# Splitting every second of the unsplit weight chunks in the last up projection of a two-layer trunk

## The diff under test

Only chunk 2 of the steps f = 0, 2, 4, 6, 8, 10 stays whole; chunk 2 of the steps 1, 3, 5, 7, 9 is split as the others are. `SPLIT` and `SPLITS_BEFORE` are worked out from `WHOLE`, so the ring of halves, the order of the splits and what each load waits for follow from it.

```diff
-WHOLE = frozenset([C_UP1 + 4 * f + WHOLE_I for f in range(PAIRS // 2)] +
+WHOLE_EVERY = 2
+WHOLE = frozenset([C_UP1 + 4 * f + WHOLE_I for f in range(0, PAIRS // 2, WHOLE_EVERY)] +
                   [c + 4 + i for c in (C_Q, C_WO) for i in range(4)])
...
                 for i in range(4):
-                    if i == WHOLE_I:
+                    if i == WHOLE_I and f % WHOLE_EVERY == 0:
                         if f == 0:
                             pe.wait_ge(h1_gained, 2)
                         whole_chunk(C_UP1 + 4 * f + i, h1_t, 2 * i, UP_BANKS[f % 3], i == 0, i == 3)
```

## The computation

```python
D_MODEL = 1024; SEQ = 512; DEPTH = 2; D_FF = 2816; CONV_WIDTH = 3   # float32

def conv_glu_ffn(h, w_up, conv_w, conv_b, w_down):
    a = h @ w_up                       # (512, 1024) @ (1024, 5632)
    c = depthwise_causal_conv(a, conv_w) + conv_b
    g, val = jnp.split(c, 2, axis=-1)
    return (jax.nn.silu(g) * val) @ w_down

for i in range(DEPTH):
    hn = rms_norm(h, mix_norm[i])
    h = h + (sgu_mixer(hn, ...) if i % 2 == 0 else swa_mixer(hn, ...))
    h = h + conv_glu_ffn(rms_norm(h, ffn_norm[i]), ffn_w_up[i], ffn_conv_w[i], ffn_conv_b[i], ffn_w_down[i])
```

## Baseline

| | before |
|---|---|
| median of 2 runs | 483.43 us (483.05 to 483.82) |
| the profiled execution | 484.09 us, span of its slowest core 482.0 us |
| spans of the eight cores | 479.7 to 482.0 us, granted clock 0.991 to 0.998 |
| busy over the span | PE 96%, DVE 79%, ACT 65%, POOL 42% |
| 400 to 450 us (in the last up projection), busy of each 10 us | PE 9.85 to 9.95, DVE 8.30 to 8.91, ACT 6.79 to 8.34, DMA share 0.97 to 1.00 |
| 450 to 460 us and 460 to 470 us (mostly the down projection) | PE 9.29 and 10.00, DVE 9.84 and 9.87, DMA share 1.00 and 0.70 |

### Profiler output for the unedited kernel

One profiled execution on the slowest core, in us unless ns is written; L12 is line 12 of the kernel. 1 busy time (PEld: TensorE's weight loads), 2 busy tenths in 40 slices (PEclk: granted clock), 3 DMA queues, 4 the chain that ended last, 5 costly groups with the idle time before them and its releaser, 6 DMA issues. The chain is left out here.

```text
span 482.0 us, 7911 instructions; the slowest of 8 cores (479.7 to 482.0 us)
## 1 busy us (share of the span) xinstructions
PE 464.3 (96%) x2828; PEld 387.9 (80%) x2828; DVE 381.7 (79%) x633; ACT 312.2 (65%) x551; POOL 201.2 (42%) x207
## 2 busy tenths in 40 slices
PE   8899999999999999999999999999989999999995
PEld 8889999999999999999999899974544445555552
DVE  3676669778478899999999976686875778888992
ACT  4745568776444888787777635457642877777970
POOL 0644500564142125555564721233110167777880
PEclk9899999999999999999999999999999999999999
DMA  8899997544697887766667686785443899999970
GB/s 224 288 293 320 217 291 242 184 134 133 192 330 222 269 258 234 231 215 218 218 208 210 199 260 207 229 240 157 146 156 111 276 328 322 324 330 324 336 267 23
DMA packets 34746, 112.89 MB, mean 234 GB/s; under 512 B 3657, under 2 KB 8185, under 8 KB 34707
## 3 DMA queue, kind: packets, MB, share of 16 engines
q1 hardware_dynamic: 32352, 110.30, 71.2%
q10 hardware_dynamic: 2227, 2.03, 2.3%
q0 software_dynamic: 128, 0.05, 0.0%
HBM read 110.92 MB, written 1.45 MB: 233 GB/s over the span
## 5 line engine op out<-in xcount | busy, mean ns | idle before, releaser
L845 DVE TENSOR_TENSOR w_l<-raw_a,w_h 128x1024 fp32r<-128x1024 f32 x127 | 157.1, 1256 | 31.1 <-ACT w_h L588 30.6
L1225 PE MATMUL ps<-hn_s,w_h 128*128 128x392 f32 x480 | 142.7, 366 | 0.3
L588 ACT ACTIVATE w_h<-raw_a 128x1024 fp32r<-128x1024 f32 x127 | 130.5, 1047 | 9.6 <-DMA raw_a<-stream 4.2
L1226 PE MATMUL ps<-hn_s,w_l 128*128 128x196 f32 x480 | 121.1, 252 | 0.0
L1226 PEld LDWEIGHTS ps<-hn_s,w_l 128*128 128x128 f32 x480 | 91.7, 191 | 0.0
L1225 PEld LDWEIGHTS ps<-hn_s,w_h 128*128 128x128 f32 x480 | 90.1, 188 | 1.7 <-issue 1.5
L1225 PE MATMUL ps<-act_s,w_h 128*128 128x392 f32 x304 | 89.2, 365 | 1.0 <-DVE w_l L845 0.6
L1226 PE MATMUL ps<-act_s,w_l 128*128 128x196 f32 x304 | 76.7, 252 | 0.0
L845 DVE TENSOR_TENSOR w_l<-raw_b,w_h 128x1024 fp32r<-128x1024 f32 x54 | 66.3, 1253 | 12.1 <-ACT w_h L588 12.1
L518 POOL TENSOR_TENSOR ff_p<-ff_c 128x196 f32<-128x196 f32 x22 | 35.2, 1599 | 57.3 <-ACT ff_c L688 57.3
L1225 PEld LDWEIGHTS ps<-act_s,w_h 128*128 128x128 f32 x304 | 57.1, 188 | 2.1 <-DVE w_l L845 1.1
(11 more groups left out here) (186 smaller groups left out, 796.0 us busy)
## 6 DMA issues: line engine op xcount, KB each, us to landing
raw_a<-stream SPq DMA_DIRECT2D x136, 512.0 KB, 6.6
raw_b<-stream SPq DMA_DIRECT2D x64, 512.0 KB, 5.8
mix_w<-ws_t SPq DMA_DIRECT2D x4, 528.0 KB, 7.7
mix_b<-b_s SPq DMA_DIRECT2D x4, 392.0 KB, 8.5
rel_lines<-line_sb ACTq DMA_DIRECT2D x1, 1138.5 KB, 14.5
h<-x_t SPq DMA_DIRECT2D x2, 520.0 KB, 5.7
bias<-rel_lines ACTq DMA_DIRECT2D x1, 845.2 KB
out<-h SPq DMA_DIRECT2D x2, 138.0 KB
```

What stands on the lines that cost most here:

```text
L588: act.activation(halves(c)[0], raw(c), ACT.Copy).then_inc(hi_split, 1)
L845: dve.tensor_tensor(halves(c)[1], raw(c), halves(c)[0].bitcast(F32), ALU.subtract)\
L1225: pe.matmul(both, stat_h, mov, start=start, stop=False)
L1226: return pe.matmul(both[:, 0], stat_l, mov_h, start=False, stop=stop)
```

## Timing with the edit

The edit cost 1.3% of the run time.

| | before | after |
|---|---|---|
| median | 483.85 us (6 runs, 483.05 to 484.54) | 490.18 us (7 runs, 489.88 to 490.42) |
| ratio | | 1.0131, 95% interval 1.0119 to 1.0144 |
| spans of the eight cores | 479.7 to 482.0 us | 485.3 to 488.7 us |
| from the first SiLU of the stage to the eleventh, core 0 | 386.32 to 450.45: 64.13 us | 385.64 to 455.76: 70.12 us |
| the same, core 4 | 386.03 to 450.18: 64.15 us | 386.17 to 456.28: 70.11 us |

In some executions, whatever the kernel, one die or both run 15 us or more longer at a lower granted clock, so every time and ratio here is of executions without that.

A forecast was written before the change was run, and what follows sets the result against it. The prediction took a loop through ScalarE and VectorE to bound the last up projection; five odd steps, each 0.3 to 0.5 us longer, add 1.5 to 2.5 us, giving 485.1 us, between 483.1 and 487.0.

The forecast's parts named there:

- a loop through ScalarE and VectorE: Last up projection: convolution's last tap, SiLU, scaled eviction and first high half pace the 6.42 us step, not TensorE.
- TensorE's saving of 0.4 us: Per newly split chunk TensorE gains about 0.4 us, 2 us in all, mostly turning into waiting.
- ScalarE's extra copy fits its wait ahead of the SiLU: Odd steps: one more copy of about 1.0 us falls into ScalarE's 1.59 us wait before the SiLU.
- VectorE's gap of 0.77 us was free for the fourth subtraction: Odd steps: the extra subtraction of 1.2 to 1.3 us fills VectorE's 0.77 us gap, leaving 0.5, perhaps 0.3 us.
- the sum of the prediction: Five odd steps of the last up projection, each 0.3 to 0.5 us longer: 1.5 to 2.5 us.
- The size of what VectorE's time costs by itself: VectorE's extra subtraction lengthens each odd step by 0.5 us, perhaps 0.3 where a short convolution wait goes too.
- a delay at the start of the down projection reaches the end: Down projection's start: the chain of waits comes from VectorE's subtraction, so the 1.5 to 2.5 us delay reaches the end.
- The other outcome it weighed, 2 us of TensorE's time coming back: Last up projection: TensorE or transfers pace the steps, VectorE's extra work fits its gaps; ending near 481.6 us; no chance given.

The follow-up runs named there:

- run 15: Not a label of a run: the words say that in some executions one die or both take 15 us or more longer, at a lower granted clock.

## Afterwards

### Why the prediction was wrong

The main cause: the change makes VectorE run four subtractions in an unbroken row in the steps 3, 5, 7 and 9, each with both inputs in SBUF, and during that row GpSimd doesn't get through the product of SiLU and values (its record is 4.44 us long in place of 1.03 us). GpSimd's first tap of the next convolution stands behind that product in its program, so VectorE's convolution waits 1.30 us for it, and a step, from one SiLU to the next, takes 7.8 us in place of 6.4. Odd steps are those whose chunk the change splits (1, 3, 5, 7, 9); the stage is the last up projection.

- **That the steps are paced by a loop through ScalarE and VectorE, not by TensorE: right, but the loop had a third engine.** With TensorE's part of the change alone the kernel was the same within 0.3% (ratio 1.0015, interval 0.9998 to 1.0033) and TensorE's saving of 0.4 us showed up as a wait of 0.39 us before the transposes. In the changed kernel TensorE's idle time in the stage rose from 0.5 to 8.3 us. (The saving itself: the prediction's figures, 1.88 less 1.38 us, give 0.5 us per chunk, and it took 0.4. TensorE was busy 1.84 us less in the stage, 0.37 us per chunk.) The transfers didn't pace the steps either: their share was 1.00 in the stage before, but on core 0 no engine waited for a load there. The third engine is GpSimd. In every step of the kernel before, VectorE's convolution waited for GpSimd's tap, by only 0.16 us; so GpSimd had no slack, and a delay of its tap had to lengthen the step.
- **That ScalarE's extra copy fits its wait ahead of the SiLU: right.** That wait is 0.64 us at the end of an even step of the changed kernel (1.59 us before, less the copy), and the even steps stayed at 6.42 us. With VectorE's extra operation alone, without ScalarE's copy, the loss was there in full (490.75 us).
- **That VectorE's gap of 0.77 us was free for the fourth subtraction, so that only 0.3 to 0.5 us per odd step would be left: this step failed.** GpSimd is in no term of that sum, and its product got through in that gap. In the changed kernel the five odd steps (core 0, from SiLU to SiLU) took 6.81, 7.78, 7.79, 7.88 and 7.78 us where one of before takes 6.41 to 6.42, together 6.0 us; the sum of the prediction had 1.5 to 2.5 us for them. In the first of the five VectorE's row still had a gap, of 0.24 us, and the product took 1.56 us. Three runs isolate the cause. One more VectorE operation of 1.22 us with both inputs in SBUF, added to the kernel before in the odd steps, gave 490.75 us (one execution; the kernel before had 484.2). With one of its inputs in PSUM, of the same 1.22 us and in the same place, it cost nothing that could be measured (ratio 1.0007, interval 0.9983 to 1.0031). And with the changed kernel's taps of the odd steps moved from the held-up GpSimd to ScalarE the kernel took 485.6 us, 1.0038 times the kernel before where the change alone gave 1.0131, though GpSimd's product still took 4.44 us. That leaves 0.4 us in each of the last four odd steps, which no run takes apart.
- **The size of what VectorE's time costs by itself: also too high.** With GpSimd unhindered, an extra VectorE operation of 1.22 us per odd step lengthened the step by nothing (6.40 us). It put off the two subtractions behind it by 0.28 us (they began 2.27 us after the first of the step, 1.99 before). Those two then ran in 2.45 us where they took 2.62 before, and the 0.16 us wait inside the convolution was gone. VectorE had no idle time left in that step, so it fitted just so. With this operation the 0.3 to 0.5 us were absent too; for a fourth subtraction, whose two inputs are both in SBUF, no run shows it apart from GpSimd. The prediction's 1.5 to 2.5 us stood between what was measured without the delay of GpSimd, about 0, and with it, about 6 us.
- **That a delay at the start of the down projection reaches the end: right.** The stage took 6.0 us longer, the kernel 6.3 us. In the kernel before the slowest core had lost 1.3 us in its first step, in which ScalarE waited 1.6 us for a load. The cores also differ by up to 3.3 us in when the stage begins, and those shifts of single executions are not explained.
- **The other outcome it weighed, 2 us of TensorE's time coming back: it did not happen.** 483.4 less 2 is 481.4 us, not the 481.6 given; the forecast doesn't hang on it.

The trace of before held the warning twice. GpSimd's product was 1.03 us long there, and it ended 0.3 us into VectorE's gap (428.31, the gap began at 427.98), while a second product of the same shape right behind it, in the gap, took 0.46 us. And at the end of the stage, where VectorE goes on into the subtractions of the down projection without a gap, the same product took 12.39 us (timeline of core 2: start, length, engine, line, instruction; x6 is a run of six):

```profile
452.44 1.22 DVE L845 TENSOR_TENSOR w_l<-raw_b,w_h 128x1024 fp32r<-128x1024 f32 x1
...
452.95 12.39 POOL L563 TENSOR_TENSOR act_s<-fq_c 128x134 fp32r<-128x134 f32 x1 [1.55 <-ACT fq_c L827]
...
453.57 6.90 DVE L845 TENSOR_TENSOR w_l<-raw_a,w_h 128x1024 fp32r<-128x1024 f32 x6
...
460.38 4.62 DVE L845 TENSOR_TENSOR w_l<-raw_b,w_h 128x1024 fp32r<-128x1024 f32 x4
...
464.93 2.90 DVE L845 TENSOR_TENSOR w_l<-raw_a,w_h 128x1024 fp32r<-128x1024 f32 x2
...
465.30 1.46 POOL L564 TENSOR_TENSOR fq_p<-fq_c 128x134 f32<-128x134 f32 x1
```

There no convolution comes behind it, so it cost nothing that the chain of waits shows. The Trainium skill, page "SBUF — State Buffer", section "Who interferes with whom", states that a VectorE instruction with two SBUF inputs contends with a GpSimd instruction that reads SBUF; the traces agree: the product took 4.44 us where the added operation had two SBUF inputs, and 1.03 us, as before, where it had one.

Not settled: why the product got in at none of the three boundaries between the four subtractions. At the end of the stage it passed over ten boundaries and got in at the eleventh, with the row still going on; on the other cores of the six profiles it took 7.85 to 13.53 us, always in steps of about 1.13 us, the distance between two subtractions. Another operation of GpSimd (the correction of the low half, 428.81 to 430.29 in the kernel before) ended 0.3 us after the first of two subtractions did. No run varied what decides this.

### What to carry to other kernels

Before you fill a gap of one engine, look at what the others do in that gap: another engine may get its work through only there, and a long record of a small operation is the sign (1.03 and 12.39 us here, 0.46 us for its twin). Where GpSimd's work lies on the loop, don't let VectorE run unbroken rows of operations with two SBUF inputs across it. Either move the dependent step to an engine that isn't held up, or take an input from PSUM where the data are there anyway. Busy shares told nothing here: the busiest engine (TensorE, 96%) had no say, and an engine at 42% (GpSimd) lengthened the loop. Look at who arrives last, even where the wait is only 0.16 us.

### What the runs showed of the hardware

- A GpSimd product of 128 x 134 that took 1.03 us where VectorE's row had a gap took 4.44 us beside an unbroken row of four operations with two SBUF inputs. It ended 0.4 us after the next VectorE operation had started (433.68 against 433.27). This was the same in all three kernels that had such a row. With one input of the second operation in PSUM it took 1.03 us again.
- Beside the longer row of the down projection the same product took 12.39 us in the kernel before, and 7.85 to 13.53 us over all cores of the six profiles. It ended 0.4 us after the start of a subtraction there too (465.34 against 464.93), but in the middle of the row.
- VectorE's records are longer too where they overlap GpSimd's, at a smaller size. Its first convolution operation, started while that product was finishing, took 0.50 us in the changed kernel, where it takes 0.28 us in the even steps. Two subtractions took 2.62 us where GpSimd's correction ran among them and 2.35 us in the unbroken row.
- One input in PSUM in place of SBUF left the length of a VectorE operation of 128 x 1024 as it was (1.22 us both), so here the choice of source changed only what its neighbour could do.
